# Matrix memory outputs with tokens on partitions, and the head norm summed along the free axis

## The edit

Numerator and denominator of a chunk are made by one pair of products with tokens on partitions and 129 columns (128 values and the sum), so the denominator is one column, and the four VectorE operations on it work on one element of each partition instead of 128. For the sample tokens the queries are laid out as eight blocks of 64 columns, zero outside their own request, and each of the eight products now gives all 64 rows. The norm of a head is a VectorE sum along the free axis and a multiplication by a column; the hidden rows are then transposed back on TensorE, 9 transposes for each head, and VectorE applies gain and gate while it reads them. The steps at which these pieces run, and the loads of the sample rows of the values (`vnw`), are moved by a step or a head.

```diff
@@ -88,9 +88,9 @@
 OUNITS = out_units()
 
 
-def sums_bank(h, c):
-
-    return 0 if h < H - 1 else 4 + c
+def turn_bank(h, c):
+
+    return 3 if h < H - 1 else 4 + c
 
 
...
@@ -193,6 +193,7 @@
         at[0] = TEMP + 10496 + 3072
         msk = place("msk", [P, M_N])
         gcol = place("gcol", [P, 9, H])
+        nmc = place("nmc", [P, 9, H])
         mpb = place("mpb", [P, H, 8])
         msb = place("msb", [P, H, NB])
         amb = place("amb", [P, 384], BF16)
...
@@ -464,12 +470,12 @@
             sp.wait_ge(grows_out, 16 * (1 + 24))
             sp.wait_ge(amb_ready, 1)
             sp.dma_start(gcol[0:SAMP, 8, :], rows[2, :, SEQ:TOK].rearrange("h p -> p h"), allow_slow_non_contiguous=True).then_inc(mix_const, 16)
+            sp.dma_start(nmc[0:SAMP, 8, :], rows[1, :, SEQ:TOK].rearrange("h p -> p h"), allow_slow_non_contiguous=True).then_inc(mix_const, 16)
 
             def load_head(h):
                 s = h % 2
                 for dst, src in ((nM[s][:], rows[0, h].unsqueeze(0).to_broadcast([P, TOK])),
                                  (kT[s][:], zqko[4 + h]), (qT[s][:], zqko[h]),
-                                 (nm[s][:], rows[1, h].unsqueeze(0).to_broadcast([P, TOK])),
                                  (v1[s][:, 0:8], vm[0:SEQ, h].rearrange("(n p) e -> p n e", p=P)),
                                  (v1[s][0:SAMP, 8], vm[SEQ:TOK, h])):
                     sp.dma_start(dst, src).then_inc(head_in[s], 16)
@@ -529,8 +535,6 @@
                             for g in range(G):
                                 sp.dma_start(dst[64 * r + 32 * half:64 * r + 32 * half + 32, g],
                                              src[g, half, :, SEQ:TOK].rearrange("(p r d) t -> r d p t", p=2, r=2)[r]).then_inc(s_const, 16)
-                for g in range(G):
-                    sp.dma_start(vnw[T * g:T * g + T], va_out[SEQ:TOK, g].rearrange("(b t) e -> t b e", t=T)).then_inc(s_const, 16)
                 load_values_s(0)
 
             load_head(0)
@@ -557,7 +561,7 @@
                         load_sample()
                 if w + LEAD < NU:
                     store_outputs(w + LEAD)
-                if h > 0 and c == 5:
+                if h > 0 and c == 6:
 
                     sp.wait_ge(head_done, h)
                     sp.dma_start(mix[h - 1], ss[:]).then_inc(hidden_stored, 16)
@@ -567,6 +571,8 @@
                     else:
                         sp.wait_ge(cs_stored, 16 * h)
                         sp.dma_start(smk[:], amasks[0:SROW, A_SAMP:A_N]).then_inc(s_const, 16)
+                        for g in range(G):
+                            sp.dma_start(vnw[T * g:T * g + T], va_out[SEQ:TOK, g].rearrange("(b t) e -> t b e", t=T)).then_inc(s_const, 16)
             for s in range(2):
                 sp.wait_ge(o_stored[s], 16 * len(UNITS[s::2]))
             for n in range(2):
@@ -814,7 +820,8 @@
                         pair_unit(j % 3, c, 18 * i + (PU_F + 3 * j + c), (3 * j + c) % 2, frees=(c == 0))
 
             pe.wait_ge(gM_ready, 1)
-            pe.transpose(ps[:, 4, 0:32], gna[:, 0:P], ident[0:32, 0:32]).then_inc(gt_full, 1)
+            pe.transpose(ps[:, 4, 0:32], gna[:, 0:P], ident[0:32, 0:32])
+            pe.transpose(ps[:, 4, 32:64], gl[:, 0:P], ident[0:32, 0:32]).then_inc(gt_full, 1)
             for j in range(2):
                 pe.wait_ge(slab_ready, S_F + 18 + j + 1)
                 for c in range(NC):
@@ -839,15 +846,13 @@
                 else:
                     pe.wait_ge(kw_ready, w)
                     pe.wait_ge(pm_ready, w)
-                if h > 0 and 3 <= c <= 5:
-                    pe.wait_ge(rs_read, 3 * (h - 1) + c - 2)
                 pe.transpose(ps[0:n, 0, 0:P], kT[s][:, tok], ident)
                 pe.matmul(ps[0:n, 1, 0:n], kT[s][:, tok], qT[s][:, tok], start=True, stop=True).then_inc(ts_full, 1)
 
             def outputs(w):
                 h, c, n, tok = where(w)
                 s = h % 2
-                num, dn = ps[:, 2, 0:n], ps[:, 2, P:P + n]
+                both = ps[0:n, 2, 0:DK + 1]
                 pe.wait_ge(pm_ready, w + 1)
                 if w >= 1:
                     pe.wait_ge(hn_ready, w)
@@ -860,24 +865,20 @@
                 if c == 8:
                     pe.wait_ge(samp_ready, h + 1)
                 more = c > 0
-                pe.matmul(num, v1[s][0:n, c, 0:DK], Pm[0:n, w % 2, 0:n], start=True, stop=not more)
+                mm = pe.matmul(both, Pm[0:n, w % 2, 0:n], v1[s][0:n, c, :], start=True, stop=not more)
                 if c == 8:
                     for q in range(NB):
-                        pe.matmul(num[:, T * q:T * q + T], Cs[s][:, q, 0:DK], qw[s][:, SEQ + T * q:SEQ + T * q + T],
-                                  start=False, stop=(q == NB - 1))
+                        mm = pe.matmul(both, qwb[:, SAMP * q:SAMP * q + SAMP], Cs[s][:, q, :], start=False, stop=(q == NB - 1))
                 elif more:
-                    pe.matmul(num, Cp[:, c % 2, 0:DK], qw[s][:, tok], start=False, stop=True)
-                mm = pe.matmul(dn, ones[0:n], Pm[0:n, w % 2, 0:n], start=True, stop=not more)
-                if c == 8:
-                    mm = pe.matmul(dn, ones, qn[:], start=False, stop=True)
-                elif more:
-                    mm = pe.matmul(dn, Cp[:, c % 2, DK:DK + 1].to_broadcast([P, P]), qw[s][:, tok], start=False, stop=True)
+                    mm = pe.matmul(both, qw[s][:, tok], Cp[:, c % 2, :], start=False, stop=True)
                 mm.then_inc(nd_full, 1)
 
             def states(w):
                 h, c, n, tok = where(w)
                 s = h % 2
                 pe.wait_ge(kw_ready, w + 1)
+                if h > 0 and 4 <= c <= 6:
+                    pe.wait_ge(hT_read, 3 * (h - 1) + c - 3)
                 if c < 8:
                     pe.wait_ge(cp_ready, 8 * h + c)
                     if c == 0 and h > 0:
@@ -893,18 +894,21 @@
                         pe.matmul(ps[:, 3 - q % 2, 0:DK + 1], kw[0:SAMP, w % 2, :], vex[:, q, :],
                                   start=True, stop=True).then_inc(su_full, 1)
 
-            def norm_head(h, c):
+            def turn_head(h, c):
 
                 a, w = CHUNKS[c]
-                pe.wait_ge(sqh_ready, h + 1)
+                pe.wait_ge(hs_ready, h + 1)
                 if h < H - 1:
-                    pe.wait_ge(kw_ready, 9 * (h + 1) + c + 3)
+                    pe.wait_ge(cp_ready, 8 * (h + 1) + c + 4)
                 else:
 
                     pe.wait_ge(p_ready, NU)
                     pe.wait_ge(pt_ready, NU)
-                pe.matmul(bank(sums_bank(h, c), w), ones, ss[:, a:a + w], start=True, stop=True).then_inc(ss_full, 1)
-
+                for k in range(3 * c, 3 * c + 3):
+                    n = SAMP if k == 8 else P
+                    o = (k - 3 * c) * P
+                    mm = pe.transpose(ps[:, turn_bank(h, c), o:o + n], hn[h % 2][0:n, k, :], ident[0:n, 0:n])
+                mm.then_inc(hT_full, 1)
 
             def tokens(t, g, blk, n=1):
 
@@ -982,10 +986,10 @@
                     states(w)
                 if u < NU:
                     att_values(u)
-                if h > 0 and 1 <= c <= 3:
-                    norm_head(h - 1, c - 1)
+                if h > 0 and 3 <= c <= 5:
+                    turn_head(h - 1, c - 3)
             for c in range(NC):
-                norm_head(H - 1, c)
+                turn_head(H - 1, c)
 
 
             def s_scores(b):
@@ -1024,7 +1028,7 @@
             def s_values(b):
 
                 if b == 0:
-                    pe.wait_ge(rs_read, 3 * H)
+                    pe.wait_ge(hT_read, 3 * H)
                 pe.wait_ge(spt_ready, b + 1)
                 pe.wait_ge(sv_in[b % 2], 16 * (b // 2 + 1))
                 if b >= 1:
@@ -1337,13 +1341,15 @@
                 act.activation(ecol[:, s], ecol[:, s], ACT.Exp)
                 act.activation(Wd[s][:, 0:SEQ], Wd[s][:, 0:SEQ], ACT.Exp)
                 act.activation(Wd[s][0:SAMP, SEQ:TOK], Wd[s][0:SAMP, SEQ:TOK], ACT.Exp).then_inc(wd_ready, 1)
+                if h == 0:
+                    act.activation(nmc[:, 0:8, :], nmc[:, 0:8, :], ACT.Exp)
+                    act.activation(nmc[0:SAMP, 8, :], nmc[0:SAMP, 8, :], ACT.Exp).then_inc(nmc_ready, 1)
                 if h > 0:
                     late_exps(h)
 
             def late_exps(h):
 
                 s = h % 2
-                act.activation(nm[s][:], nm[s][:], ACT.Exp)
                 act.activation(wsc[:, s, 1:2], wsc[:, s, 1:2], ACT.Exp)
                 act.activation(qw[s][:], qw[s][:], ACT.Exp).then_inc(exp_ready, 1)
 
@@ -1363,19 +1369,14 @@
 
             def head_squares(h):
                 act.wait_ge(hn_ready, 9 * (h + 1))
-                if h > 0:
-                    act.wait_ge(hidden_stored, 16 * h)
-                act.activation(ss[:], hn[h % 2][:], ACT.Square).then_inc(sqh_ready, 1)
-
-            def head_scale(h, c):
-                a, w = CHUNKS[c]
-                act.wait_ge(ss_full, 3 * h + c + 1)
```

(113 more changed lines are left out.)

## What the kernel has to compute

```python
def mlstm_chunk_step(carry, inp):
    C, n, m = carry
    q, k, v, ig, lf = inp
    ...
    qk = jnp.einsum('bhtk,bhsk->bhts', q, k) * w_intra
    num = w_inter[..., None] * jnp.einsum('bhvk,bhtk->bhtv', C, q) + jnp.einsum('bhts,bhsv->bhtv', qk, v)
    den = w_inter * jnp.einsum('bhk,bhtk->bht', n, q) + jnp.sum(qk, axis=-1)
    h = num / jnp.maximum(jnp.abs(den), jnp.exp(-m_t))[..., None]
    ...
    C_new = decay[..., None, None] * C + jnp.einsum('bhs,bhsv,bhsk->bhvk', w_s, v, k)
    n_new = decay[..., None] * n + jnp.einsum('bhs,bhsk->bhk', w_s, k)
    return (C_new, n_new, m_new), h
...
    hm, (C, n, m) = mlstm_scan(qm, km, vm, ig_log, lf, C0, n0, m0)
    hm = hm * lax.rsqrt(jnp.mean(hm * hm, axis=-1, keepdims=True) + EPS)
    hm = hm.reshape(B, S, M_WIDTH) * g_mhead.astype(F32) * jax.nn.sigmoid(og.astype(F32))
    y_m = hm.astype(dt) @ w_up_m
```

## Baseline

| what | value |
|---|---|
| time, median of 3 | 2913.02 us |
| the profiled execution's own time | 2910.29 us |
| its span | 2908.4 us |
| TensorE matmul (PE) busy | 2752.8 us, 95% |
| VectorE (DVE) busy | 1008.0 us, 35% |
| ScalarE (ACT) busy | 414.8 us, 14% |
| GpSimd (POOL) busy | 1040.6 us, 36% |
| mean granted TensorE clock | 0.957 |
| share of PE in the chain that ended last | 85% |

### One profiled run, no edit

The page is one execution under the profiler, slowest core; times in us unless marked ns, Lnnn a source line. Parts: engine busy times, 40 slices in busy tenths (PEclk is TensorE's granted clock), DMA queues, the critical chain, the costliest instruction groups (busy, mean ns, idle before and its releaser), DMA issues.

```text
span 2908.4 us, 41826 instructions
## 1 busy us (share of the span) xinstructions
PE 2752.8 (95%) x16340; PEld 2629.6 (90%) x16340; DVE 1008.0 (35%) x2047; ACT 414.8 (14%) x847; POOL 1040.6 (36%) x1588
## 2 busy tenths in 40 slices
PE   6899999999989999999979988888999999999997
PEld 5899999999989999999967774388999999999997
DVE  7322222222282111330036655552732222222226
ACT  4100000000030010001124331110310000000002
POOL 5444444444454444444200001205454444444440
PEclk9999999999999999999978877899999999999998
DMA  4111111111114322223153234543011111111101
GB/s 151 44 44 43 43 43 43 43 43 43 43 52 147 109 90 86 93 92 105 47 187 102 91 100 174 219 156 121 30 45 49 51 44 43 43 43 43 43 0 62
DMA packets 86263, 222.06 MB, mean 76 GB/s; under 512 B 10548, under 2 KB 64236, under 8 KB 71180
## 3 DMA queue, kind: packets, MB, share of 16 engines
q1 hardware_dynamic: 61528, 191.02, 19.2%
q10 hardware_dynamic: 24628, 29.50, 2.8%
HBM read 174.61 MB, written 45.89 MB: 76 GB/s over the span
## 4 chain that ended last, share of the span: by engine, by line
PE 85%; issue 6%; DVE 5%; DMA 2%; ACT 1%; POOL 1%; SPq 0%; DVEq 0%; POOLq 0%; ACTq 0%
PE ps L719 17%; PE ps L723 17%; PE ps L722 17%; PE ps L692 8%; PE ps L695 8%; PE ps L696 8%; PE ps L934 2%; PE ps L955 1%; DVE htmp L1521 1%; DVE h_lo L1529 1%; PE ps L942 1%; PE ps L893 1%; DMA raw<-stream 1%; POOL wlo L676 1%; DMA kc<-kc_in 1%
## 5 line engine op out<-in xcount | busy, mean ns | idle before, releaser
L671 POOL TENSOR_TENSOR whi<-raw,con 128x256 fp32r<-128x256 f32 x792 | 472.2, 633 | 1784.6 <-PE ps L719 1115.3
L719 PE MATMUL ps<-h_hi,whi 128*128 128x384 f32 (+1 forms) x3072 | 1011.8, 329 | 22.8 <-POOL wlo L676 14.2
L723 PE MATMUL ps<-h_hi,wlo 128*128 128x384 f32 (+1 forms) x3072 | 1008.6, 328 | 0.3 <-issue 0.3
L722 PE MATMUL ps<-h_lo,whi 128*128 128x384 f32 (+1 forms) x3072 | 1008.4, 328 | 0.0
L719 PEld LDWEIGHTS ps<-h_hi,whi 128*128 128x128 f32 x3072 | 577.7, 188 | 28.7 <-POOL wlo L676 16.2
L722 PEld LDWEIGHTS ps<-h_lo,whi 128*128 128x128 f32 x3072 | 577.7, 188 | 0.6
L723 PEld LDWEIGHTS ps<-h_hi,wlo 128*128 128x128 f32 x3072 | 577.5, 188 | 0.0
L676 POOL TENSOR_TENSOR wlo<-raw,whi 128x256 fp32r<-128x256 f32 x792 | 573.5, 761 | 0.0
L692 PE MATMUL ps<-act_hi,whi 128*128 128x384 f32 (+1 forms) x1056 | 348.1, 330 | 14.4 <-DVE x L1551 14.4
L1560 DVE TENSOR_TENSOR ps<-silu,ps 128x384 f32<-128x384 f32 x132 | 71.3, 540 | 830.4 <-PE ps L723 539.2
L695 PE MATMUL ps<-act_lo,whi 128*128 128x384 f32 (+1 forms) x1056 | 347.0, 329 | 0.0
(11 more groups left out here) (200 smaller groups left out, 2419.2 us busy)
## 6 DMA issues: line engine op xcount, KB each, us to landing
raw<-stream SPq DMA_DIRECT2D x99, 1024.0 KB, 4.9
vc<-vc_in SPq DMA_DIRECT2D x8, 1170.0 KB, 6.2
kc<-kc_in SPq DMA_DIRECT2D x8, 1152.0 KB, 9.8
zgate<-stage ACTq DMA_DIRECT2D x16, 384.0 KB, 2.5
sgate<-zgate SPq DMA_DIRECT2D x16, 384.0 KB, 3.3
zqko<-stage ACTq DMA_DIRECT2D x12, 384.0 KB, 2.5
oc<-o_att SPq DMA_DIRECT2D x8, 396.0 KB, 6.2
va_out<-sva ACTq DMA_DIRECT2D x24, 130.0 KB, 1.8
```

The costliest lines, as they stand in the source:

```text
L671: pool.tensor_tensor(whi[:, j, cut], raw[:, j, cut], con[:, C_ONES:C_ONES + 1].to_broadcast([P, SPLIT]), ALU.mult).then_inc(hi_split, 1)
L719: mm = pe.matmul(out, w_hi, h_hi[:, k, a:a + w], start=(k == 0), stop=False)
L722: pe.matmul(out, w_hi, h_lo[:, k, a:a + w], start=False, stop=False)
L723: mm = pe.matmul(out, w_lo, h_hi[:, k, a:a + w], start=False, stop=(k == KT - 1))
```

## Timing with the edit

Run time went down by 1.1%.

The changed kernel takes 2883.51 us, median of 4 (2876.47 to 2887.46), against 2914.18 us of the kernel before on the same chip: ratio 0.989, with a 95% interval of 0.9869 to 0.991, so 1.1% faster. Run again beside the experiments it took 2880.8 us against 2915.28 us, ratio 0.9876 (0.9849 to 0.9903). The forecast was 2885 us.

A forecast was written before the change was run, and what follows sets the result against it. The prediction took TensorE, busy 241.92 of 267.00 us, as the bound. Net 26 us less TensorE work, some 3 us of it in the tail, plus 6 us of stalls, less 3 us of waits, was put at about 28 us: 2885 us (2867 to 2901).

The forecast's parts named there:

- TensorE sets the pace; what leaves it leaves the time: Changed part of the mixing stage: TensorE busy 241.92 of 267.00 us, so removed TensorE work, net 26 us, shortens the time.
- The size of the other TensorE terms: TensorE, mixing stage: norm sums 8.3 us and narrower forms about 8 removed; 36 transposes, 7 us, and wider sample products, 11, added.
- Stalls give back 6 us, and 3 us come back as waits: Ends of heads and last steps without attention: shorter VectorE chains return about 6 of 25 us TensorE idle; new waits cost 3.
- The feared longer wait for the copy of the turned attention weights: Attention copy: less TensorE work to hide behind; with the head norm's VectorE load, some 3 us come back as waits.
- The other worry: Head norm: a reduction and a multiplication over all rows of a head load VectorE, part of the same 3 us of waits.
- The tail: After the last chunk, where VectorE and ScalarE set the end: some 3 us of the 26 us TensorE saving falls there.
- The clock as the way to the other side: TensorE's clock, already 0.77, falls as shorter steps leave it waiting, cancelling the saving: 2920 us; chance of slower 0.03.
- The sum of 28 us: Whole change: the forecast's total saving from TensorE work and stalls, less returning waits, about 28 us, giving 2885 us.

## Review

### Why the time was right and the reasons were not

The main cause of the 31 to 34 us is that VectorE and ScalarE hold TensorE up less, and not that TensorE has less to do. With only ScalarE's row-wide passes shortened in the kernel before, it ran 13.0 us faster; with only the denominator's vector operations narrowed, 8.0 us (the ratio to the kernel before is 0.9958 in both, some 7 to 17 us); with both, and no TensorE instruction removed, 24.0 us, 2890.79 for 2914.74 us (18 to 33 us). "The stretch" below is the part from the first attention product of the mixing stage to the last hidden rows, 283.3 us before the change and 259.0 and 252.0 us in two profiles after it.

- **"TensorE sets the pace; what leaves it leaves the time."** This step failed. The denominator products, 28 us of busy time in the two main forms (15.5 and 12.8 us), were worth nothing that could be measured. Left out of the kernel before, they made it no faster (3.9 us slower by the medians, ratio 1.0012, interval 0.9997 to 1.0027); put back into the changed kernel, where nothing reads them, they cost 0.2 us (2881.02 for 2880.8 us). The share of busy time, 241.92 of 267 us, was read as a bound, but by the counts of instructions a busy microsecond is worth little more than half at the low clock level: the first profile of the changed kernel has 82 TensorE instructions in the 20 us from 1512 to 1532 us at a clock of 0.50, and 29 in the 4 us from 1536 us on at 1.00. The granted clock over the stretch was 0.76 before, 0.71 with the products left out, 0.74 and 0.76 in the two profiles of the changed kernel and 0.85 with the products put back. With the products left out the busy time of the stretch fell by only 3.0 us, and the idle time rose by 3.0 us: the work removed was paid for in clock and in waits.
- **The size of the other TensorE terms.** Widening the sample products from 8 to 129 columns was priced at 11 us from the state products; it took 2.0 us in one profile and 3.6 us in the other (9.4 to 11.4 and 13.0 us of busy time). The transposes were priced at 0.20 us each and took 0.19 (4.9 us for 26). All terms together were to leave TensorE 26 us less work; its busy time in the stretch fell by 13.2 us in one profile and 19.2 us in the other. The norm sums and the transposes were not tested alone.
- **"Stalls give back 6 us, and 3 us come back as waits."** The direction was right and the size far too small. TensorE's idle time in the stretch fell from 39.5 to 28.4 us, and its waits for ScalarE from 12.8 to about 3 us. Shortening the two engines alone was worth 24.0 us, about twice the idle time that they ended (12.1 us in the profile): the same 1215 instructions were also busy 12.9 us less, as the clock rose from 0.76 to 0.81. So fewer waits came with a higher clock. The feared longer wait for the copy of the turned attention weights did not come: 2.6 us instead of 6.9. The other worry, that the head norm's new passes load VectorE, is borne out: TensorE's waits for VectorE in the stretch fell only from 12.2 to 11.3 us. The narrow operations still count, for with them made wide again the changed kernel took 14.2 us more (2895.0 for 2880.8 us).
- **ScalarE was left out of the sum.** The change takes from it in each head the exponential of the stabiliser row and, in the norm, three copies and the row-wide forms of the logarithm and the exponential (1202 and 1110 ns, each behind a table load of 1283 ns). The attention copy stands behind them in order, and TensorE behind that copy. With all these passes short in the kernel before, it was 13.0 us faster. The Trainium skill, in "ScalarE: Activation LUTs", section "What ACT_TABLE_LOAD costs", puts a table load at 1283 ns; the trace agrees, and the loads are there before and after (5.1 us for four, twice), so it is the passes beside them that made the difference.
- **The tail.** Some 3 us of the TensorE saving were placed there; from the last hidden rows to the end of the span the first two profiles show 0.9 us less (1152.8 to 1151.9), and the second profile of the changed kernel 1.7 us more (1154.5), so no saving is shown. The forecast's own terms, 26 and 6 less 3, make 29 us, or 26 without the tail; 28 is neither.
- **The clock as the way to the other side.** The forecast named a falling clock, from shorter steps that leave TensorE waiting more often, with the time ending at 2920 us. Where the products alone were left out this happened: the wait for the turned weights rose from 6.9 to 10.2 us, the clock fell to 0.71, and the time was 2918.65 us. It did not turn the sum round: with the shorter waits of the same change the clock stayed about where it was, 0.74 and 0.76 for 0.76.

The sum of 28 us came near the measured 31 to 34 us by luck: an overpriced term (26 us of TensorE work, worth about nothing where it was tested) and an underpriced one (3 us net of stalls, worth 24) made up for each other. From 24.0 to the full 31 to 34 us, 7 to 10 us remain, which is within the noise of the two figures (18 to 33 us, and 26 to 38 us by the interval of the first series). The waits of the next scores for ScalarE's copies of the norm sums (still 3.2 us with ScalarE's passes short) are gone with the new norm and may belong there; the rest was not taken apart.

The Trainium skill, in "TensorE: Matmul & The Clock Gate", section "What's actually happening", says that the throttled state is the default and that activity releases it. The rows agree in kind: the added products went with a clock of 0.85 for 0.76. They also show that an engine which the profile counts as busy throughout can stay at the low level: from 1512 to 1532 us of the changed kernel TensorE was busy without a gap and the clock was 0.50. What in the mix of instructions makes the difference was not tested.

### What to carry to other kernels

Before pricing a saving on TensorE by its busy time, look at the granted clock of that stretch: here, at 0.76, removing 28 us of busy products saved nothing, while 24 us came from the engines that TensorE waits for. Go by the list of waits, and ask which long operations stand ahead of the awaited one in its engine's order (here a logarithm and an exponential of whole rows ahead of the attention copy). When two engines take turns in holding up a third, shortening one moves waits to the other (6.9 to 9.7 us here, with the vector operations short), so test them together as well as alone. And look whose execution a profile is of: here those with the products put back, with ScalarE's passes short and with both engines short are of the fastest execution of their kernel, up to 8.4 us under its median.

### What the runs showed of the hardware that was not expected

- TensorE work that nothing reads can be free. 136 more instructions in the stretch took no time that could be measured (2881.02 for 2880.8 us): TensorE's busy time was 218.77 us with them and 224.60 without, at a granted clock of 0.85 and 0.76.
- In the first head, after the wait for loads that ends at about 1487 us, the clock came up to 2.4 GHz at about 1534 us in one profile of the changed kernel and at about 1517 us in the other. The stretch was 259.0 and 252.0 us long; those 7 us are more than half of the spread of the kernel's own times (2874.07 to 2886.03 us in one series). Worked out from rows of 4 us each, it came up 38 to 41 us after the first attention product in the five profiles of kernels that have the denominator products, and 40 to 62 us after it in the five without them.
- ScalarE's row-wide passes put back as one block in each head of the changed kernel made TensorE wait up to 5.5 us at a time for the copy behind them, 16.6 us in all, and 5.1 us more in the tail. They cost 30.9 us over the kernel, and the clock of the stretch was 0.69, the lowest of all runs.
